# A 31-tap convolution in two phases, with its gated input in DRAM and the pool's map folded into a projection weight

### What is the reference?

```python
h = jnp.einsum("btd,de->bte", x, w_in)                        # (B, T, D_IN)
a_bg, a_cg, a_v, a_z, b_v, b_g, b_z, c_u, c_z = jnp.split(h, splits, axis=-1)
y_a = a_bg * causal_depthwise_conv(a_cg * a_v, conv_a_w, conv_a_b) * silu(a_z)     # 3 taps
u_b = causal_depthwise_conv(b_v * jax.nn.sigmoid(b_g), conv_b_w, conv_b_b)         # 31 taps
y_b = silu(layer_norm(u_b, ln_b_g, ln_b_b)) * silu(b_z)
p = multiscale_causal_pool(c_u)             # trailing means over 2, 4, 8, 16 minus the token
p = jnp.einsum("btgc,gcd->btgd", p, pool_w) + pool_b
y_c = p.reshape(bsz, t, W_C) * pool_scale * silu(c_z)
out = jnp.einsum("bte,ed->btd", jnp.concatenate([y_a, y_b, y_c], -1), w_out)
return layer_norm(DEEPNORM_ALPHA * x + out, ln_g, ln_b)
```

### Which lines change?

The convolution is done in two phases: even and odd tokens lie in separate streams, and one weight column pair per channel makes two output tokens at once. A 128-row operand now has 16 channels, 2 phases and 4 shifts, a 128x32 weight gives 16 channels by 2 output phases, and 4 steps j over half as many columns take the place of 8; a group is done in two halves r of 64 channels, each over the whole unit. For this the gated value is split by VectorE into the two streams (`ub`, now a ring of three tiles), GpSimd stores each tile to a DRAM tensor `ustream`, and SyncE loads the shifted operands from there once the unit's last tile of the group has landed. The result comes out in a layout of channel by phase; ScalarE writes it to `cbt`, and SyncE's DMA moves it to `cb`. The tails kept between units for B go. The pool's map is multiplied into the projection weight of c_u once per layer (`fo`, on TensorE, in even units), stored to `wfold` and loaded from there in the odd unit; `pp` and ScalarE's step behind it go. The diff, cut to its core:

```diff
+PIECES = ([(0, 1), (2,)], [(0, 1)], [(0, 1, 2)], [(0, 1)])
...
-    def conv(u, g, t):
-        n = UNIT_TILES[u][t][1]
-        it = P.add("cv", (u, g, t), 8 * (n + 50), hold=int(1.7 * US))
-        if g == 3:
-            ready = max(it.end + int(5.0 * US), P.ln_free)
-            P.ln_free = ready + 12 * US
-            P.wait_for(ready, lambda: stats1(u, t))
+    def conv(u, g, r):
+        h = 2 * (4 * u + g) + r
+
+        def go():
+            due = P.col
+            if h >= 3:
+                due = P.cv_end[h - 3] + int(12.0 * US) if h - 3 in P.cv_end else P.col + US
+            if h and h - 1 not in P.cv_end:
+                due = max(due, P.col + US)
+            if due > P.col:
+                P.wait_for(due, go)
+                return
+            for p, tl in enumerate(PIECES[u]):
+                n = sum(UNIT_TILES[u][t][1] for t in tl) // 2
+                it = P.add("cv", (u, g, r, p), 4 * (n + 40), hold=int(1.4 * US))
+            P.cv_end[h] = it.end
+            if g == 3 and r == 1:
+                for t in range(len(UNIT_TILES[u])):
+                    P.wait_for(it.end + int((6.0 + 16.0 * t) * US), lambda t=t: stats1(u, t))
+        return go
...
-        lag = int((14 if u == 0 else 10) * US)
-        if u == 0 and m < 2:
-            lag += 6 * US
-        if len(UNIT_TILES[u]) == 2 and g == 3:
-            P.wait_for(b.end + lag, conv_pair(u, order[m:m + 1]))
-        elif m % 2 == 1:
-            P.wait_for(b.end + lag, conv_pair(u, order[m - 1:m + 1]))
+        if t == len(UNIT_TILES[u]) - 1:
+            for r in range(2):
+                P.u_free = max(b.end + int(4.2 * US), P.u_free) + int(3.0 * US)
+                P.wait_for(P.u_free + int(10.0 * US), conv(u, g, r))
+
+    def fold(u, i):
+        for h in range(2):
+            P.add("fo", (u, i, h), 4 * 150, hold=int(1.5 * US))
...
+        if u % 2 == 0 and g == 3:
+            fold(u, t)
 
     def C_step(u, i, t):
-        it = group("Cu", u, i, t, int(1.8 * US))
+        group("Cu", u, i, t, int(1.8 * US))
         group("Cz", u, i, t, int(1.6 * US))
-        n = UNIT_TILES[u][t][1]
-        P.wait_for(it.end + int(7 * US), lambda: P.add("pp", (u, i, t), n + 6, hold=int(1.7 * US)))
+        if u % 2 == 0 and (i, t) == (1, 0):
+            fold(u, 3)
...
+    ud_d = nc.dram_tensor("ustream", [NL, 4, 128, 2, TOK // 2], BF16, kind="Internal").ap()
+    wf_d = nc.dram_tensor("wfold", [NL, 4, 128, 1024], BF16, kind="Internal").ap()
...
+        Lm = sb("Lm", [128, 2, 8, 4, 32], BF16)
+        w4 = sb("w4s", [128, 2, 256], BF16)
+        dm = sb("dmask_s", [128, 16], BF16)
...
+        ub = sb("ub", [128, 3, 512], BF16)
+        cbt = sb("cbt", [128, 3, 512], BF16)
...
-        bank_u = sb("ucq", [128, 3360], F32)
+        bank_u = sb("ucq", [128, 3240], F32)
         ps = [st.enter_context(nc.psum_tensor("ps%d" % i, [128, 512], F32)) for i in range(8)]
 
-        U0 = [bank_u[:, 824 * i:824 * i + 824].bitcast(BF16) for i in range(4)]
-        U1 = [bank_u[:, 1080 * i:1080 * i + 1080].bitcast(BF16) for i in range(3)]
+        U = [bank_u[:, 1080 * i:1080 * i + 1080].bitcast(BF16) for i in range(3)]
         sm = [bank_u[:, 528 * i:528 * i + 528] for i in range(2)]
         qp = [bank_u[:, 1056 + 512 * i:1568 + 512 * i] for i in range(2)]
-        dpl = [bank_u[:, 2080 + 256 * i:2336 + 256 * i].bitcast(BF16) for i in range(2)]
-        sC = [bank_u[:, 2592 + 256 * i:2848 + 256 * i].bitcast(BF16) for i in range(3)]
+        sC = [bank_u[:, 2080 + 256 * i:2336 + 256 * i].bitcast(BF16) for i in range(3)]
...
-                        pe.wait_ge(d_w[k % NSLOT], 16 * (k // NSLOT + 1))
+                        if x.kind == "Cu" and u % 2 == 0:
+                            pe.wait_ge(sem["fld"], num["fo", (u, g, 1)])
+                        else:
+                            pe.wait_ge(d_w[k % NSLOT], 16 * (k // NSLOT + 1))
                         x_ready(u, t, tok, n, half)
...
-                u, g, t = it.key
-                n = UNIT_TILES[u][t][1]
-                d = reach(u, t, 32)[2]
-                q = 4 * u + g
+                u, g, r, p = it.key
+                q, h = 4 * u + g, u_half(u, g, r)
                 po = bank(it)
                 pe.wait_ge(sem["diag"], q + 1)
-                pe.wait_ge(d_u[uslot[it.key]], d_u_at[it.key])
-                w = n + d + 28
-                uv = (U1 if u % 2 else U0)[uslot[it.key]][:, 0:4 * w].rearrange("p (s c) -> p s c", s=4)
-                for j in range(8):
+                pe.wait_ge(d_u[h % 3], 64 * (h // 3 + 1))
+                w = pairs(u) + 12
+                uv = U[h % 3][:, 0:4 * w].rearrange("p (s c) -> p s c", s=4)
+                tl = PIECES[u][p]
+                n = sum(UNIT_TILES[u][t][1] for t in tl) // 2
+                b = (UNIT_TILES[u][tl[0]][0] - UNIT_TILES[u][0][0]) // 2
+                for j in range(4):
                     for s4 in range(4):
-                        o = mm(po[32 * s4:32 * s4 + 32, 0:n], lhsT=Lm[:, q % 2, s4, j, :], rhs=uv[:, s4, d + 4 * j:d + 4 * j + n],
-                               start=(j == 0), stop=(j == 7), tile_position=(0, 32 * s4))
+                        o = mm(po[32 * s4:32 * s4 + 32, 0:n], lhsT=Lm[:, q % 2, 4 * r + s4, j, :], rhs=uv[:, s4, b + 4 * j:b + 4 * j + n],
+                               start=(j == 0), stop=(j == 3), tile_position=(0, 32 * s4))
                 o.then_inc(sem["cv"], 1)
 
...
-            def pool_product(it):
-                u, i, t = it.key
-                n = UNIT_TILES[u][t][1]
-                c = num["Cu", it.key]
+            def fold(it):
+                u, i, h = it.key
+                k = wfirst[u, 28 + 2 * i]
                 po = bank(it)
                 pe.wait_ge(sem["d_pw"], 32)
-                pe.wait_ge(sem["dpl"], c)
-                mm(po[:, 0:n], lhsT=pw[:, u // 2, CG[i], :], rhs=dpl[c % 2][:, 0:n], start=True, stop=True).then_inc(sem["pp"], 1)
+                pe.wait_ge(d_w[k % NSLOT], 16 * (k // NSLOT + 1))
+                for j in range(4):
+                    o = mm(po[:, 128 * j:128 * j + 128], lhsT=wrg[:, k % NSLOT, 4 * h + j, :], rhs=pw[:, u // 2, CG[i], :], start=True, stop=True)
+                o.then_inc(sem["fo"], 1)
...
-                        act.wait_ge(sem["xsub"], 2 * total["L", u - 1])
+                    u, g, r, p = k
+                    m = num["cv", k]
+                    n = sum(UNIT_TILES[u][t][1] for t in PIECES[u][p]) // 2
                     act.wait_ge(sem["d_par"] if u < 2 else sem["d_parb"], 16)
-                    act.wait_ge(sem["cv"], num["cv", k])
-                    run(cb[:, g, off:off + n], ps[P.at["cv", k].bank][:, 0:n], AF.Identity, "cbe", scale=0.5, bias=pcol(u // 2, g, 4))
+                    if m > 3:
+                        act.wait_ge(d_cb[m % 3], d_cb_at[m - 3])
+                    act.wait_ge(sem["cv"], m)
+                    run(cbt[:, m % 3, 0:n], ps[P.at["cv", k].bank][:, 0:n], AF.Identity, "cbe", scale=0.5, bias=pcol(u // 2, g, 4 + 5 * r))
...
-                elif stage == "qpp":
-                    u, i, t = k
-                    n = UNIT_TILES[u][t][1]
-                    m = num["Cu", k]
-                    act.wait_ge(sem["yC"], m - 2)
-                    act.wait_ge(sem["kb"], 2)
-                    act.wait_ge(sem["pp"], m)
-                    run(qp[m % 2][:, 0:n], ps[P.at["pp", k].bank][:, 0:n], AF.Identity, "qpp", scale=pcol(u // 2, CG[i], 8), bias=bsc[:, u // 2, CG[i]:CG[i] + 1])
+                elif stage == "fld":
+                    u, i, h = k
+                    act.wait_ge(sem["fo"], num["fo", k])
+                    run(wrg[:, wfirst[u, 28 + 2 * i] % NSLOT, 4 * h:4 * h + 4, :].rearrange("p k c -> p (k c)"), ps[P.at["fo", k].bank][:], AF.Copy, "fld")
...
-                tt_(Lm[:, q % 2].rearrange("p s j c -> p (s j) c"), dm[:].unsqueeze(1).to_broadcast([128, 32, 32]),
-                    w4[:, u // 2, 32 * g:32 * g + 32].unsqueeze(2).to_broadcast([128, 32, 32]), ALU.mult, "diag")
+                tt_(Lm[:, q % 2].rearrange("p s j (c o) -> p (s j) c o", o=2), dm[:].unsqueeze(1).unsqueeze(3).to_broadcast([128, 32, 16, 2]),
+                    w4[:, u // 2, 64 * g:64 * g + 64].rearrange("p (a o) -> p a o", o=2).unsqueeze(2).to_broadcast([128, 32, 16, 2]), ALU.mult, "diag")
...
+                    n, m = reach(u, t, 32)[1], num["Bg", k]
+                    if m > 3:
+                        dve.wait_ge(d_us[m % 3], 16 * ((m - 1) // 3))
                     dve.wait_ge(sem["gate"], m)
-                    stt_(ub[:, g % 2, c:c + n], sgc[:, m % 2, 0:n], 1.0, ps[P.at["Bv", k].bank][:, 0:n], ALU.add, ALU.mult, "glu")
...
+                    stt_(ub[:, m % 3, 0:n].rearrange("p (o b) -> p o b", o=2), sgc[:, m % 2, 0:n].rearrange("p (b o) -> p o b", o=2), 1.0,
+                         ps[P.at["Bv", k].bank][:, 0:n].rearrange("p (b o) -> p o b", o=2), ALU.add, ALU.mult, "glu")
...
```

(163 more changed lines are left out.)

74 lines of the change are left out of this document (25 added, 49 removed), and 2 rows, old and new, of the table names.

### Where does the old version spend its time?

One profiled execution on the slowest core, in us unless ns is written; L12 is line 12 of the kernel. 1 busy time (PEld: TensorE's weight loads), 2 busy tenths in 40 slices (PEclk: granted clock), 3 DMA queues, 4 the chain that ended last, 5 costly groups with the idle time before them and its releaser, 6 DMA issues.

```text
span 804.6 us, 15460 instructions; the slowest of 8 cores (801.2 to 804.6 us)
## 1 busy us (share of the span) xinstructions
PE 773.6 (96%) x5290; PEld 414.7 (52%) x5290; DVE 476.5 (59%) x802; ACT 310.5 (39%) x536; POOL 164.2 (20%) x246
## 2 busy tenths in 40 slices
PE   8999789999999999999999999999999999999994
PEld 7556456664444444445555566666444444444441
DVE  0222466874665468774455557887456646867568
ACT  1133276453231375444222258545211136634330
POOL 5101013211122211111222221411111221110091
PEclk9999899999999999999999999999999999999998
DMA  8988949996698775463698896995667755360052
GB/s 118 185 161 147 231 71 131 157 167 109 155 220 175 157 180 86 60 93 58 138 185 185 187 207 121 143 169 83 111 158 166 178 132 133 55 92 1 1 183 105
DMA packets 76604, 108.53 MB, mean 135 GB/s; under 512 B 24112, under 2 KB 45536, under 8 KB 76016
## 3 DMA queue, kind: packets, MB, share of 16 engines
q0 software_dynamic: 29072, 61.33, 47.0%
q1 hardware_dynamic: 47456, 46.20, 22.5%
HBM read 116.78 MB, written 16.78 MB: 166 GB/s over the span
## 4 chain that ended last, share of the span: by engine, by line
PE 76%; DMA 7%; DVE 5%; issue 4%; ACT 4%; SPq 2%; POOL 1%; DVEq 0%; ACTq 0%; POOLq 0%
PE ps L511 50%; PE ps L580 18%; PE ps L527 6%; DMA ucq<-ub 3%; DMA xT<-xint 3%; SPq L1273 2%; ACT L616 1%; DMA par<-params 1%; ACT sgc L616 1%; PE ps L555 1%; DVE sgc L810 1%; DVE xT L810 1%; DVE Xn L813 1%; DVE Rb L810 1%; DVE uac L813 1%
## 5 line engine op out<-in xcount | busy, mean ns | idle before, releaser
L511 PE MATMUL ps<-xT,wrg 128*128 128x512 bf16 (+6 forms) x2880 | 530.3, 339 | 6.2 <-DMA xT<-xint 4.2
L511 PEld LDWEIGHTS ps<-xT,wrg 128*128 128x128 bf16 x2880 | 279.8, 98 | 238.0 <-issue 16.2
L580 PE MATMUL ps<-wo,yb 128*128 128x512 bf16 x768 | 178.5, 379 | 0.0
L1150 POOL DMA_DIRECT2D wrg<-w_in_r x144 | 77.2, 538 | 435.7 <-PE ps L511 424.7
L580 PEld LDWEIGHTS ps<-wo,yb 128*128 128x128 bf16 x768 | 75.1, 98 | 86.0 <-issue 0.4
L810 DVE SCALAR_TENSOR_TENSOR Rb<-Rb,ps 128x512 f32<-128x512 f32 (+1 forms) x59 | 40.2, 681 | 79.4 <-PE ps L580 78.4
L810 DVE SCALAR_TENSOR_TENSOR sgc<-uac,par,sgc 128x384 f32<-128x384 f32 (+3 forms) x80 | 51.7, 647 | 34.6 <-ACT sgc L616 30.4
L616 ACT ACTIVATE sgc<-ps 128x384 f32<-128x384 f32 (+3 forms) x40 | 20.8, 520 | 133.0 <-PE ps L511 131.1
L527 PE MATMUL ps<-ucq,Lm 128*32 128x384 bf16 (+3 forms) x1280 | 62.0, 347 | 8.5 <-DVE sA L813 5.0
L810 DVE SCALAR_TENSOR_TENSOR Rb<-Rb,mv,lnbc_s 128x1024 f32<-128x1024 f32 x48 | 61.5, 1280 | 7.4 <-POOL mv L1162 6.2
L810 DVE SCALAR_TENSOR_TENSOR ub<-sgc,ps 128x384 bf16<-128x384 f32 (+3 forms) x40 | 23.4, 588 | 49.0 <-ACT sgc L616 49.0
(11 more groups left out here) (85 smaller groups left out, 513.6 us busy)
## 6 DMA issues: line engine op xcount, KB each, us to landing
wrg<-w_in_r POOLq DMA_DIRECT2D x144, 256.0 KB, 5.7
ucq<-ub SPq DMA_DIRECT2D x64, 135.0 KB, 4.3
Rb<-xin SPq DMA_DIRECT2D x16, 512.0 KB, 6.6
x1s<-Rb POOLq DMA_DIRECT2D x16, 512.0 KB, 5.6
Rb<-x1s SPq DMA_DIRECT2D x13, 512.0 KB, 4.4
ucq<-ub SPq DMA_DIRECT2D x64, 103.0 KB, 5.1
wo<-w_out_r POOLq DMA_DIRECT2D x24, 256.0 KB, 11.6
out<-Rb POOLq DMA_DIRECT2D x8, 512.0 KB, 4.8
```

What stands on the lines that cost most here:

```text
L511: o = mm(p[:, 0:n], lhsT=wrg[:, k % NSLOT, kk, :], rhs=xT(kk, tok, n), start=(kk == 0), stop=(kk == 7))
L580: o = mm(po[0:n, :], lhsT=yb[:, ec, off:off + n], rhs=wo[:, ec, 512 * h:512 * h + 512], start=(idx == 0), stop=(idx == 11))
L1150: pool.h.dma_start(out=wrg[:, k % NSLOT].rearrange("p k c -> p (k c)"), in_=w_in_d[u // 2, ci]).then_inc(d_w[k % NSLOT], 16)
```

### How fast was the old version?

| | |
|---|---|
| time, median of 3 runs | 805.7 us (805.37 to 807.72) |
| profiled execution, time and span | 806.17 us, span 804.6 us |
| TensorE (PE) busy | 773.6 us (96%) |
| VectorE (DVE), ScalarE (ACT), GpSimd (POOL) busy | 476.5, 310.5, 164.2 us |
| DMA queues' packet time, share of 16 engines' span | software (GpSimd) 47.0%, hardware (SyncE) 22.5% |
| chain that ended last | PE 76%, DMA 7%, DVE 5%, issue 4%, ACT 4% |

### What did the forecast say?

The prediction took TensorE to bound the kernel, busy for 773.6 of 804.6 us. Savings of 31 + 13 - 4.5, about 39 us, would give 766; with 10 us given back it expected 776 us, range 764 to 791.

### Did it help?

The kernel needs nearly the same time, 0.38% less.

The changed kernel took 804.12 us (median of all 20 runs) against 806.22 us for the kernel before on the same chips: a ratio of 0.9962 with a 95% interval of 0.9953 to 0.9971. The profiled execution took 801.94 us.

The account below looks back on a forecast made before the run.

Parts of the forecast that it names:

- TensorE bounds the kernel: Whole kernel: TensorE is busy for 773.6 of 804.6 us, so work taken from it in the middle units comes off almost whole.
- the 776 us forecast for the whole: Whole kernel: expected time after the change, range 764 to 791 us, with chance 0.88 of being faster.
- the sum of the savings: On TensorE: 31 us for the convolution plus 13 for the pool products less 4.5 for the fold, about 39 us.
- the 10 us taken off again: Estimated saving given back to loads, small packets and the convolution input's two trips, mostly in unit 0 and later units' starts.
- 31 us off for the convolution: Convolution on TensorE: 62.0 us before; half as many steps leave 640 matmuls, 22.1 us plus about 8.8 in unit 0.
- 13 for the pool's products: Pool products on TensorE go: 11.3 us in their two large forms, about 13 with the small ones.
- 4.5 back for the fold: The fold adds 64 matmuls of 128 columns on TensorE, at 13.6/192 us per column, 4.5 us.
- the smaller matmuls of unit 0: Unit 0's 256 convolution matmuls of 336 and 192 columns, scaled by columns from the same row, about 8.8 us.
- 14 us fit the planned lag of some 17: Convolution's input: store 5.7 us, load 4.3, gate and issue about 4; fits the lag, little to spare where queues are full.
- The rival that was named: Unit 0: queued stream stores fill the ring, gating holds banks, TensorE stalls 48 us, ending near 814; chance of slower 0.08.

### Why was the forecast wrong?

**The main cause.** The change took about 30 us of work off TensorE, and nearly all of it was given back because the convolution's path got longer: its gated input goes through DRAM, and its result is copied by DMA from `cbt` to `cb` before the layer norm. TensorE, which works in a fixed order, stood before data on this path, 20 us more idle than before (31.0 to 50.7 us). The copy back is the larger part: without it the kernel took 778.05 us (ratio 0.9662, 0.9623 to 0.9701) against 804.12 with it; with only the operand's loads not behind the stores it took 786 to 790 us. Without it and with the operand's loads not behind the stores (below: the kernel with the short path) it took 774.52 us (0.9611, 0.9595 to 0.9628), TensorE being idle no more than before the change (29.7 us).

**Right: TensorE bounds the kernel, and work taken from it comes off.** The parts B of units 1, 2 and 3, where the output projection fills the gaps, went from 96.7, 97.0 and 94.6 to 89.1, 89.4 and 87.0 us, and the kernel with the short path took 774.52 us. That this is next to the 776 us forecast for the whole is luck: the sum of the savings was 9 us too high, and the 10 us taken off again were meant for the long path, which that kernel does not have.

**The sum was 9 us too high.** The forecast took 31 us off for the convolution, 13 for the pool's products, and 4.5 back for the fold: 39 us. Busy time fell by 23.9 us at a lower clock, and by 30.4 us in the kernel with the short path, whose clock was that of before (773.6 less 743.2). Most of the difference is the pool's products: their busy time is latency that overlaps the next matmuls. Two neighbours in TensorE's timeline of the kernel before (start, length):

```profile
163.22 0.33 PE L555 MATMUL ps<-ucq,pw 128*128 128x384 bf16 x1
163.38 2.76 PE L511 MATMUL ps<-xT,wrg 128*128 128x384 bf16 x16
```

The product is shown as 0.33 us, but the next group starts 0.16 us behind it. Over all 40 products the time up to the start of the next matmul comes to 7.3 of 13.5 us, so the 13 us were worth about 7. The Trainium skill says in "Trainium Kernel Development and Optimization", Performance Expectations, that matmul busy time is a bad metric for how close a kernel is to roofline, because matmuls are pipelined; this trace shows the overlap, with 0.33 against 0.16 us. The convolution itself came out at 32.7 us at the old clock where 30.9 were forecast. In that forecast the smaller matmuls of unit 0 stand at 8.8 us; scaled by columns alone, as it says, they would be 7.6, and they measured 10.1.

**The step that failed: "14 us fit the planned lag of some 17", and 10 us given back.** The forecast held that the gated value would reach the convolution within the time that TensorE's fixed order leaves for it, and took only 10 us off its saving; the runs show 26, namely 20 of idle time and 6 by the clock, for which it had no term. The step had two faults. It added the trips up to the convolution (store 5.7, load 4.3, 4 of gate and issue) and stopped there. The third trip, from `cbt` to `cb`, stands behind the convolution and before the statistics, and it was counted only as bytes. And it took median landings for each. At the end of B in unit 1 the three took 9.03, 8.12 and 7.75 us, and issuing the eight loads took 4.9 more. At these places they meet the transposes, residual loads and weight loads of the next stage (DMA share 0.94 at 280 to 300 us); that these are what slows them was not tested. The first half of the convolution began 18.5 us after the store had started, and the statistics 32.6 us after it. The place was wrong as well: the 10 us were expected mostly in unit 0 and at the starts of later units, but the starts (B) of units 1 to 3 each gained 7.6 us, and the A parts of units 1 and 2 lost 5.4 and 8.9.

**What was given back, term by term.** 39 us forecast, less 9 that were not there, less 20 of new idle time, less 6 by the clock, leaves 4; the spans differ by 4.2. The 6 us are worked out from the mean granted clock: 1 less 0.989 of 804.6 us is 8.9 us, 1 less 0.981 of 800.4 is 15.2. The clock's dips stand at idle stretches: at 480 to 500 us TensorE was busy for 14.87 of 20 us and the granted clock was 0.91 in this and the next 20 us, where the kernel before had 1.00; of the two levels, 1.2 and 2.4 GHz, that is 2.4 for most of the stretch and 1.2 for the rest. The rows of the changed kernel (busy times, clock, DMA share, GB/s), then of the kernel before:

```profile
480.00:500.00 20.00, 14.87 (x113) 8.77 (x111) 8.51 (x16) 5.80 (x12) 1.21 (x3) 0.91 0.94 149
500.00:520.00 20.00, 20.00 (x126) 12.65 (x124) 9.84 (x21) 12.04 (x24) 5.81 (x11) 0.91 0.74 105
...
480.00:500.00 20.00, 19.91 (x138) 12.58 (x131) 15.05 (x27) 16.78 (x31) 2.11 (x4) 1.00 0.70 136
500.00:520.00 20.00, 19.61 (x133) 12.81 (x132) 14.82 (x26) 13.80 (x26) 7.46 (x15) 1.00 0.91 122
```

Not every idle stretch costs clock: at 280 to 320 us TensorE was busy for 16.9 of each 20 us, and the granted clock stayed at 1.00. In the kernel with the short path the mean clock was back at 0.990 to 0.994.

**How the copies cost.** Three ways, and the runs bound them. With the copies still issued by SyncE but nobody waiting for them the kernel took 790 to 802 us (ratio 0.9846, 0.9716 to 0.9976). With these copies issued by ScalarE it took 785.03 us (0.9745, 0.972 to 0.9769). So 7 us are the price of their packets (11,500 of 86,300) and of ScalarE's issuing, and 17 us that of waiting for them and of their place in SyncE's in-order queue, where a copy waits for ScalarE and the operand's loads stand behind it; SyncE waited 61.2 us for `cbt` in the changed kernel. By the time of the slowest core the split of the 17 stays open.

The median core says more. The median of the eight cores' spans was 794.0 to 799.5 us in the runs of the changed kernel, 780.4 to 788.2 with copies in SyncE's queue that nobody waits for, 776.2 to 779.7 with them in ScalarE's queue, and 771.8 to 773.5 without copies; no two of these ranges touch. On that core some 13 of 25 us are thus the waiting for the copies to land, some 6 their place in SyncE's queue, and some 6 their packets and ScalarE's issuing; the chips differed by about 1 us in that median (802.2 to 803.7 for the kernel before). It is the same by stages on core 1: the A parts of units 0, 1 and 2 took 82.0, 69.4 and 73.3 us in the changed kernel, 76.3, 62.8 and 64.5 with copies in SyncE's queue that nobody waits for, and 70.7, 64.1 and 64.5 without copies. But a single core can lose as much by the queue alone: the slowest of that run took 77.1, 69.4 and 71.1 us.

The Trainium skill has in "Trainium Kernel Development and Optimization", Key Constraints, that transfers from the three queues run on the same 16 engines and that issuing from several engines saves the sequencer's issue time only. No run here decides on that, since none separates the issue time in SyncE's queue from the waits that stand before it there.

One of the waits is seen directly. ScalarE's timeline at 107.93 us of the changed kernel, and TensorE's behind it:

```profile
107.93 0.42 ACT L646 ACTIVATE cbt<-ps,par 128x192 bf16<-128x192 f32 x1 [10.18 <-DMA cb<-cbt]
...
108.50 4.75 PE L538 MATMUL ps<-xT,wrg 128*128 128x384 bf16 x19 [6.14 <-ACT cbt L646]
```

ScalarE, with three `cbt` tiles and in order too, stood 10.18 us for a copy to land before it could use a tile again. Meanwhile it emptied no PSUM bank, and TensorE stood 6.14 us for one. A DMA behind the convolution thus stalled projections that have nothing to do with it. The copy that ended this wait was issued at 96.11 us and took 11.69 us to land; SyncE had issued a load of 1,024 KB (`lnbc_s`) at 92.86 us, ahead of it in the same queue. That this load held it up is likely, but no run shows it.

**The rival that was named** (stream stores queue behind weights, the ring of three `ub` tiles fills, the gating holds banks, 814 us) did not happen to TensorE. VectorE stood once, for 8.32 us, before a full ring, but no wait of TensorE for a bank stands behind it. Part B of unit 0 had 12.0 us of idle time against 7.0, of which 6.3 are one wait for the convolution's operand, and took 75.0 us for 74.8.

**How far the order alone helps.** With the convolution placed 8 us later and the statistics 6 us later, and nothing else changed, the ratio was 0.983 (0.9752 to 0.9908): some 11 us back. The A parts of units 1 and 2 were then as short as before the change. Unit 0 took 183.6 us, between the 191.1 of the changed kernel and the 178.3 of the short path, and the last layer norm came late for the last output projection (58.6 us behind unit 3 instead of 52.6).

### What carries over to other kernels?

Count a saving on the bound engine only after writing down every transfer that the change puts on the path to it and from it to its next use, including the copy that merely sorts a layout. Price each trip by its landing in the stretch where it happens, not by its median, and compare the sum with the lag that the fixed order gives. Where one engine works in a fixed order, late data costs at three places: the engine itself, the engine that empties its banks, and the clock behind the idle stretch.

### What did the runs show of the hardware that was not expected?

A store in the queue that carries the weights can stop that queue's own issuer. The changed kernel at the start, GpSimd's timeline (start, length, idle before and its releaser):

```profile
27.58 2.12 POOL L1241 DMA_DIRECT2D ustream<-ub  x3 [15.99 <-DVE ub L839]
37.58 0.67 POOL L1241 DMA_DIRECT2D ustream<-ub  x1 [7.88 <-DVE ub L839]
38.14 1.23 POOL L1175 DMA_DIRECT2D wrg<-w_in_r  x2
```

VectorE's at the same time:

```profile
36.48 1.08 DVE L839 SCALAR_TENSOR_TENSOR ub<-sgc,ps 128x384 bf16<-128x384 f32 x2 [8.32 <-DMA ustream<-ub]
```

VectorE needed a free `ub` tile and waited 8.32 us for a store of 80 KB to land; GpSimd waited for VectorE's next tile, and the weight loads that stood behind that store in its program went out only at 38.14 us. The DMA share at 20 to 40 us was 0.78, against 1.01 in the kernel before: the DMA engines had room while weights were held up. TensorE did not come to wait for these weights: its last wait for one in this part ended at 26.80 us.

A small copy within SBUF (64 KB and less) took 1.8 to 12.1 us to land, median 5.4, little less than a 256 KB weight load (median 6.5).

The stalls differ from core to core: in the profiled executions the spans of the eight cores lay within 3.4 us before (801.2 to 804.6) and within 9.4 after (791.0 to 800.4), and the slowest counts. The run with unwaited copies had cores from 772.3 to 793.0 us.
